# Expert rows added into DRAM by the scatter instead of stored in a slot each

## The chip, the cores and the metric

The kernel runs on one core of one Trainium2 chip. The metric is device time in microseconds of one execution; less is better. The core has a matrix engine (TensorE, PE), a vector engine (VectorE, DVE), a scalar engine (ScalarE, ACT), a general engine (GpSimd, POOL), a queue engine (SyncE, SP) that here only issues transfers, and 16 DMA engines that move all data.

## The reference

One layer of a diffusion backbone over 384 tokens of width 1024 (128 context, 256 latent): attention and convolution branches, then a mixture of experts, all float32. Only the second sub-layer and the end matter here:

```python
_, idx = lax.top_k(masked, TOP_K)            # 8 of 64 experts for each token
gates = jnp.sum(jax.nn.one_hot(idx, N_EXPERTS) * w[..., None], axis=1)
hid = jax.nn.silu(einsum('td,edf->tef', t, exp_w_gate)) * einsum('td,edf->tef', t, exp_w_up)
hid = hid * gates[:, :, None]
routed = jnp.einsum('tef,efd->td', hid, exp_w_down)
shared = (jax.nn.silu(t @ sh_w_gate) * (t @ sh_w_up)) @ sh_w_down
x = x + gate2 * (routed + shared)            # then y = rmsnorm(x, final_g)
```

384 tokens with 8 experts each make 3072 pairs of a token and an expert, 48 for an expert on average. A row of 1024 floats is 4 KB, and the three weights of one expert are 1 MB each.

## The kernel before

**Front** (0 to about 570 us): attention, convolution, projections, router. POOL writes the residual `x1` (L687) and the normed rows `h2_d` (L690) to DRAM. DVE computes the routing table `vals` (L1361 to L1381): for each expert and token the row's index to read, the row's index to write (8 times the token, plus the rank of the expert among the token's eight, which takes three scans), and the gate in two parts. The shared expert's output `shy` goes to DRAM as `sh_d` (L619); ACT waits for that (L1015).

**Loop over experts**, one step for each of 64 experts, unrolled by 8 and pipelined over about four steps:

- SP loads gate and up weights (L595) and down weights (L602) into six buffers `raw`, two experts deep. A gate or up buffer may be loaded again when DVE has read it (`glo_done`), a down buffer by `dlo_done`.
- POOL gathers the expert's rows `xg` from `h2_d` (L699, indirect DMA), with the list `ixt` that DVE makes (L1409). The instruction always names 128 rows; entries beyond the expert's own rows are out of bounds and move no row. Valid entries stand first, at partitions 0 upwards.
- ACT and DVE split each float32 weight into a high and a low part (L946 and L1438 for gate and up, L953 and L1444 for down), for three fast products in place of a slow one. PE turns the rows (8 transposes, L1563), then does 24 products for gate and up and 12 for down (L1553 to L1555).
- ACT copies the result to `ys` (L983, L984), two buffers in turn; it first waits until the scatter of two steps ago has landed (L982).
- POOL scatters `ys` (L708) to `y_d`, 3072 rows of 4 KB, one slot for each pair, so that nothing is added in DRAM.

In a step of POOL the gather for three steps ahead is issued first, then the scatter of three steps ago.

**End** (from 1226 us): SP waits for all scatters, then for each of 3 tiles of 128 tokens and 2 halves of the columns loads 8 slots per token (2 MB, L637) and the shared part (256 KB, L639), and `tg`, `fgr`, `tx` (gate vector, final gain, residual; L642 to L647). DVE adds the nine parts (L1507 to L1509), multiplies and adds (L1512, L1514). ACT sums squares (L1025) and takes the root (L1028), DVE scales (L1526), SP stores (L651).

Of the kernel before, what the change touches and what calls it, by code (L numbers as in the profile page):

```python
# [26 lines left out]
P = 128  # L27
# [108 lines left out]
def hybrid_step(nc, x_prompt, x_sample, cache_ckv, cache_krope, c, c_ctx, mod_w, mod_b, norm1_g, w_in,  # L136
# [11 lines left out]
    with ExitStack() as ctx:  # L148
# [91 lines left out]
        rrk = sb("rrk", [P, NT, NE], R + 6.75)  # L240
# [28 lines left out]
        ixt = sb("ixt", [P, UNROLL, 2], R + 8.25, I32)  # L269
# [6 lines left out]
        slots = [sb(f"slots{i}", [P, TOPK + 1, 512], A + 9 + 18 * i) for i in range(4)]  # L276
        tx = [sb(f"tx{i}", [P, D], A + 81 + 4 * i) for i in range(2)]
        tg = sb("tg", [P, 2, D], A + 89)
        tsum = [sb(f"tsum{i}", [P, D], A + 97 + 4 * i) for i in range(2)]
        fgr = sb("fgr", [P, D], A + 105)  # L280
        tjunk = sb("tjunk", [P, 512], A + 109)
        tout = [sb(f"tout{i}", [P, D], A + 113 + 4 * i) for i in range(2)]
# [5 lines left out]
        y_d = dram("y_d", [T * TOPK, D])  # L288
        sh_d = dram("sh_d", [P, NT, D])
# [13 lines left out]
        def cst_of(name, rows=P):  # L303
# [61 lines left out]
        slots_in, tx_in, tail_in = [sem(f"slots_in{i}") for i in range(4)], [sem(f"tx_in{i}") for i in range(2)], sem("tail_in")  # L365
        tsum_done, t2_done, tss_done, trv, tra, y_done = (
            sem(n) for n in ("tsum_done", "t2_done", "tss_done", "trv", "tra", "y_done"))
        y_out = [sem(f"y_out{i}") for i in range(2)]
# [125 lines left out]
        def _(sp):  # L494
# [124 lines left out]
            sp.dma_start(sh_d, shy[:, :, :]).then_inc(sh_out, 16)  # L619
# [3 lines left out]
            N = value(sp, last * UNROLL + UNROLL)  # L623
            sent = value(sp, (last * UNROLL + UNROLL) * 8)
            sp.wait_ge(rtab_done, 1)
            sp.wait_ge(dn_filled, N)
            sp.wait_ge(ys_done, N)
            for u in range(2):
                sp.wait_ge(scattered[u], sent)
            sp.wait_ge(sh_out, 16)  # L630
            sp.wait_ge(x1_out, 16)
            rows = y_d.rearrange("(t k) d -> t k d", k=TOPK)
            for n in range(2 * NT):
                t, b = n // 2, n % 2
                if n >= 4:
                    sp.wait_ge(tsum_done, n - 3)
                sp.dma_start(slots[n % 4][:, 0:TOPK, :],  # L637
                             rows[t * P:(t + 1) * P, :, 512 * b:512 * b + 512]).then_inc(slots_in[n % 4], 16)
                sp.dma_start(slots[n % 4][:, TOPK, :], sh_d[:, t, 512 * b:512 * b + 512]).then_inc(slots_in[n % 4], 16)  # L639
                if n == 0:  # L640
                    for cc in range(2):
                        sp.dma_start(tg[:, cc, :], mod_row(5, cc).partition_broadcast(P)).then_inc(tail_in, 16)  # L642
                    sp.dma_start(fgr[:, :], final_g.rearrange("(a n) -> a n", a=1).partition_broadcast(P)).then_inc(tail_in, 16)
                if b == 0:
                    if t >= 2:
                        sp.wait_ge(t2_done, 2 * (t - 1))
                    sp.dma_start(tx[t % 2][:, :], x1_d[:, t, :]).then_inc(tx_in[t % 2], 16)  # L647
            for t in range(NT):
                sp.wait_ge(y_done, t + 1)
                dst = y_prompt[0] if t == 0 else y_sample[0, (t - 1) * P:t * P, :]  # L650
                sp.dma_start(dst, tout[t % 2][:, :]).then_inc(y_out[t % 2], 16)  # L651
            for u in range(2):
                sp.wait_ge(y_out[u], 16 * ((NT + 1 - u) // 2))
# [4 lines left out]
        def _(pool):  # L658
# [27 lines left out]
            pool.wait_ge(x1_done, 2 * NT)  # L686
            pool.dma_start(x1_d, x1[:, :, :]).then_inc(x1_out, 16)  # L687
# [4 lines left out]
            def gather(i, k):  # L692
                j = i * UNROLL + k
                listed, turned = value(pool, j + 1), value(pool, j - 1)
                pool.wait_ge(rtab_done, 1)
                pool.wait_ge(list_done, listed)
                if from_step(j, 2):
                    pool.wait_ge(xt_filled, turned)
                pool.indirect_dma_start(xg[k % 2][:, :], None, h2_d,  # L699
                                        bass.IndirectOffsetOnAxis(ap=ixt[:, k % UNROLL, 0:1], axis=0),  # L700
                                        bounds_check=T - 1, oob_is_err=False).then_inc(gathered[k % 2], 16)

            def scatter(i, k):
                j = i * UNROLL + k
                filled = value(pool, j + 1)
                pool.wait_ge(rtab_done, 1)
                pool.wait_ge(ys_done, filled)
                pool.indirect_dma_start(y_d, bass.IndirectOffsetOnAxis(ap=ixt[:, k % UNROLL, 1:2], axis=0),  # L708
                                        ys[k % 2][:, :], None,
                                        bounds_check=TOPK * T - 1, oob_is_err=False).then_inc(scattered[k % 2], 16)  # L710
# [19 lines left out]
        def _(act):  # L730
# [285 lines left out]
            in_order(act, step)  # L1016


            for t in range(NT):
                for b in range(2):  # L1020
                    n = 2 * t + b
                    act.wait_ge(t2_done, n + 1)
                    if n:
                        act.wait_ge(tss_done, n)
                    act.activation(tjunk[:, :], tsum[t % 2][:, 512 * b:512 * b + 512], ACT.Square,  # L1025
                                   accum_out=stat[:, 16 + n:17 + n]).then_inc(tss_done, 1)
# [5 lines left out]
        def _(dve):  # L1032
# [330 lines left out]
            for t in range(NT):  # L1363
                ins = dve.tensor_tensor_scan(rrk[:, t, :], ones[:, 0:NE], rmsk[:, t, :], 0.0, ALU.mult, ALU.add)
            link(dve, "v", ins)
            link(dve, "v", dve.tensor_tensor(rrk[:, :, :], rrk[:, :, :], rmsk[:, :, :], ALU.subtract))
            link(dve, "v", dve.tensor_scalar(rgs[:, :, 0], token, float(TOPK), -float(NO_TOKEN), ALU.mult, ALU.add))
            link(dve, "v", dve.tensor_scalar(rgs[:, :, 1], token, -float(NO_TOKEN), None, ALU.add))
            per_token = [rgs[:, :, v:v + 1].to_broadcast([P, NT, NE]) for v in range(2)]
            dve.tensor_tensor(vals[:, :, 1, :], rrk[:, :, :], per_token[0], ALU.add)  # L1370
            dve.tensor_scalar(rtmp[:, :, :], rmsk[:, :, :], 0.0, None, ALU.mult)
            link(dve, "v", dve.tensor_tensor(rsc[:, :, :], rsc[:, :, :], rmsk[:, :, :], ALU.mult))
            dve.tensor_tensor(vals[:, :, 0, :], rtmp[:, :, :], per_token[1], ALU.add)
# [5 lines left out]
            link(dve, "v", dve.tensor_copy(vals[:, :, 2, :], rgate[:, :, :]))  # L1379
            dve.tensor_tensor(vals[:, :, 3, :], rgate[:, :, :], vals[:, :, 2, :].bitcast(F32), ALU.subtract)  # L1380
# [19 lines left out]
            def list_of(i, k):  # L1400
# [8 lines left out]
                dve.tensor_scalar(ixt[:, k % UNROLL, :], p[:, 0:2], float(NO_TOKEN), None, ALU.add)  # L1409
                dve.tensor_reduce(gsl[:, k % UNROLL:k % UNROLL + 1], p[:, 2:4], AX, ALU.add).then_inc(list_done, 1)  # L1410
# [86 lines left out]
            def summed(n):  # L1497

                t, b = n // 2, n % 2
                cols, cc, sl = slice(512 * b, 512 * b + 512), cond_of(t), slots[n % 4]  # L1500
                ts = tsum[t % 2][:, cols]
                dve.wait_ge(slots_in[n % 4], 32 * (n // 4 + 1))
                if n >= 4:
                    dve.wait_ge(tss_done, n - 3)
                    dve.wait_ge(y_done, t - 1)
                for w in (4, 2):
                    link(dve, "v", dve.tensor_tensor(sl[:, 0:w, :], sl[:, 0:w, :], sl[:, w:2 * w, :], ALU.add))  # L1507
                link(dve, "v", dve.tensor_tensor(ts, sl[:, 0, :], sl[:, 1, :], ALU.add))
                dve.tensor_tensor(ts, ts, sl[:, TOPK, :], ALU.add).then_inc(tsum_done, 1)  # L1509
                dve.wait_ge(tsum_done, n + 1)  # L1510
                dve.wait_ge(tail_in, 48)
                link(dve, "v", dve.tensor_tensor(ts, ts, tg[:, cc, cols], ALU.mult))  # L1512
                dve.wait_ge(tx_in[t % 2], 16 * (t // 2 + 1))
                dve.tensor_tensor(ts, ts, tx[t % 2][:, cols], ALU.add).then_inc(t2_done, 1)  # L1514

            def normed(t):

                dve.wait_ge(tss_done, 2 * t + 2)
                link(dve, "v", dve.tensor_tensor(stat[:, 54 + t:55 + t], stat[:, 16 + 2 * t:17 + 2 * t],
                                                 stat[:, 17 + 2 * t:18 + 2 * t], ALU.add))  # L1520
                dve.tensor_scalar(stat[:, 57 + t:58 + t], stat[:, 54 + t:55 + t], 1.0 / D, EPS, ALU.mult, ALU.add).then_inc(trv, 1)
# [7 lines left out]
            for n in range(2 * NT):
                summed(n)  # L1530
                if n >= 2 and n % 2 == 0:
                    normed(n // 2 - 1)
# [419 lines left out]
```

## Time and profile before

| | |
|---|---|
| median of 3 runs | 1294.45 us (1291.81 to 1297.4) |
| profiled execution, its own time | 1295.51 us |
| its span | 1293.7 us |
| PE / DVE / ACT / POOL busy | 87% / 83% / 62% / 16% |
| moved by DMA | 330.22 MB |
| mean granted TensorE clock | 0.942 |

The page has a strip of 40 slices of the span. The experts' loop is slices 19 to 37: PE, DVE and DMA show 8 or 9 tenths there at once. In the last three slices PE stands still and DMA goes on. The queue q1 carries what SP issues, q0 what POOL issues. The share given for a queue is the time of its packets divided by 16 engines' time in the window, so share x 16 x length is engine time.

### The profile page before, as it was taken

The numbers are of one execution on the slowest core, as the hardware profiler recorded it, in microseconds if no ns is written. First come the engines' busy times: TensorE is split into PE (matmuls) and PEld (weight loads), VectorE is DVE, ScalarE is ACT, GpSimd is POOL, SyncE is SP. The second block draws the span as 40 slices with busy tenths as digits, with TensorE's granted clock in tenths as the row PEclk, the third lists the DMA queues.
The fourth block names the chain that finished last, engine by engine and source line by source line (L and its number), as shares of the span: only waits on it lengthen the run. The fifth ranks groups of instructions, "written<-read, shape, count | busy, mean of one in ns | idle before, by whom it ended". The sixth has DMA issues, their size and how long they took to land.

```text
span 1293.7 us, 16924 instructions
## 1 busy us (share of the span) xinstructions
PE 1129.8 (87%) x5675; PEld 943.5 (73%) x5675; DVE 1068.6 (83%) x1454; ACT 798.3 (62%) x1006; POOL 210.9 (16%) x154
## 2 busy tenths in 40 slices
PE   3899999789889995788999999999999999999700
PEld 1599999654458984677888788888888888887500
DVE  2759999999976737557989999999999999898448
ACT  5453333567766513236878787788888888887401
POOL 1000000300000010011422122244323322231100
PEclk9799999889999998598999999999999999999955
DMA  8663456325536155337999999999999999998296
GB/s 306 181 159 107 137 163 165 110 87 164 163 101 227 66 197 207 124 135 294 370 355 356 368 348 356 357 374 354 358 356 354 361 365 363 350 368 330 93 343 242
DMA packets 124636, 330.22 MB, mean 255 GB/s; under 512 B 26181, under 2 KB 67560, under 8 KB 99623
## 3 DMA queue, kind: packets, MB, share of 16 engines
q1 hardware_dynamic: 102136, 294.65, 62.7%
q0 software_dynamic: 20144, 31.75, 6.8%
q10 hardware_dynamic: 2304, 3.15, 0.7%
q8 instruction: 30, 0.49, 0.2%
q14 instruction: 22, 0.18, 0.0%
HBM read 328.22 MB, written 43.24 MB: 287 GB/s over the span
## 4 chain that ended last, share of the span: by engine, by line
PE 45%; DMA 24%; DVE 21%; ACT 5%; issue 3%; SPq 1%; ACTq 0%; DVEq 0%; POOLq 0%
DMA raw<-in_exp_w_down_dram 18%; PE bank L1553 13%; PE bank L1555 13%; PE bank L1554 13%; DVE lgu L1438 4%; DVE lo L1040 3%; PE bank L1563 3%; DVE lo L1444 3%; ACT hi L953 3%; DVE zb L1141 2%; DMA raw<-in_mod_w_dram 2%; DVE mx L1216 1%; DMA raw<-in_w_out_dram 1%; DMA slots<-sh_d 1%; DVE slots L1507 1%
## 5 line engine op out<-in xcount | busy, mean ns | idle before, releaser
L1438 DVE TENSOR_TENSOR lgu<-raw,hgu 128x2048 fp32r<-128x2048 f32 x128 | 292.2, 2284 | 5.6 <-ACT hgu L946 5.6
L946 ACT ACTIVATE hgu<-raw 128x2048 fp32r<-128x2048 f32 x128 | 244.5, 1911 | 4.6 <-DMA sh_d<-shy 4.6
L1553 PE MATMUL bank<-hgu,xgh 128*128 128x512 f32 x512 | 206.5, 403 | 11.2 <-DVE lgu L1438 11.1
L1555 PE MATMUL bank<-hgu,xgl 128*128 128x512 f32 x512 | 201.4, 393 | 0.0
L1554 PE MATMUL bank<-lgu,xgh 128*128 128x512 f32 x512 | 200.1, 391 | 0.0
L1444 DVE TENSOR_TENSOR lo<-raw,hi 128x2048 fp32r<-128x2048 f32 x64 | 147.1, 2299 | 46.8 <-ACT hi L953 46.5
L1040 DVE TENSOR_TENSOR lo<-raw,hi 128x2048 fp32r<-128x2048 f32 (+2 forms) x65 | 142.1, 2192 | 51.0 <-ACT hi L740 51.0
L953 ACT ACTIVATE hi<-raw 128x2048 fp32r<-128x2048 f32 x64 | 122.8, 1919 | 66.8 <-DMA raw<-in_exp_w_down_dram 66.7
L740 ACT ACTIVATE hi<-raw 128x2048 fp32r<-128x2048 f32 (+2 forms) x65 | 118.8, 1834 | 42.0 <-DMA raw<-in_w_out_dram 21.1
L1141 DVE SCALAR_TENSOR_TENSOR zb<-zb,cwt 128x400 f32<-128x400 f32 x240 | 135.3, 628 | 0.6
L699 POOL DMA_INDIRECT xg<-h_d,ixt x64 | 66.1, 1033 | 419.6 <-DVE gsl L1410 415.9
L708 POOL DMA_INDIRECT y_d<-ys,ixt x64 | 117.6, 1837 | 56.0 <-ACT ys L984 36.2
L1553 PEld LDWEIGHTS bank<-hgu,xgh 128*128 128x128 f32 x512 | 96.8, 189 | 33.7 <-issue 15.5
L1555 PEld LDWEIGHTS bank<-hgu,xgl 128*128 128x128 f32 x512 | 96.6, 189 | 21.3
L1554 PEld LDWEIGHTS bank<-lgu,xgh 128*128 128x128 f32 x512 | 96.9, 189 | 18.5
L1553 PE MATMUL bank<-hi,hdh 128*128 128x512 f32 x256 | 106.5, 416 | 2.4 <-DVE hdl L1466 1.4
L1555 PE MATMUL bank<-hi,hdl 128*128 128x512 f32 x256 | 100.8, 394 | 0.0
L1554 PE MATMUL bank<-lo,hdh 128*128 128x512 f32 x256 | 99.6, 389 | 0.0
L1450 DVE TENSOR_TENSOR xgl<-bank,xgh 128x512 fp32r<-128x512 f32 x128 | 82.1, 684 | 6.7 <-ACT xgh L961 6.7
L1553 PE MATMUL bank<-hTh,hi 128*128 128x384 f32 x256 | 85.7, 335 | 0.0
L1554 PE MATMUL bank<-hTl,hi 128*128 128x384 f32 x256 | 85.6, 334 | 0.0
L1555 PE MATMUL bank<-hTh,lo 128*128 128x384 f32 x256 | 85.6, 334 | 0.0
(285 smaller groups left out, 2134.7 us busy)
## 6 DMA issues: line engine op xcount, KB each, us to landing
raw<-in_exp_w_gate_dram SPq DMA_DIRECT2D x64, 1024.0 KB, 13.2
raw<-in_exp_w_up_dram SPq DMA_DIRECT2D x64, 1024.0 KB, 9.1
raw<-in_exp_w_down_dram SPq DMA_DIRECT2D x64, 1024.0 KB, 12.5
raw<-in_mod_w_dram SPq DMA_DIRECT2D x24, 1024.0 KB, 5.2
slots<-y_d SPq DMA_DIRECT2D x6, 2048.0 KB, 15.1
raw<-in_w_in_dram SPq DMA_DIRECT2D x16, 512.0 KB, 5.4
raw<-in_w_in_dram SPq DMA_DIRECT2D x8, 1024.0 KB, 5.5
raw<-in_w_o_attn_dram SPq DMA_DIRECT2D x4, 1024.0 KB, 5.0
```

What stands on the lines that cost most here:

```text
L708: pool.indirect_dma_start(y_d, bass.IndirectOffsetOnAxis(ap=ixt[:, k % UNROLL, 1:2], axis=0), ys[k % 2][:, :], None, bounds_check=TOPK * T ...
L740: act.activation(hi[(i - NI) % NHL][:, 0:k * w], raw[(i - NI) % NRAW][:, 0:k * w], ACT.Copy).then_inc(hi_done, 1)
L946: act.activation(hgu[k % 2][:, :, w, :], src, ACT.Copy).then_inc(ghi_done, 1)
L953: act.activation(hi[s][:, :], raw[s][:, :], ACT.Copy).then_inc(dhi_done, 1)
L1040: dve.tensor_tensor(lo[(i - NI) % NHL][:, 0:k * w], raw[(i - NI) % NRAW][:, 0:k * w], hi[(i - NI) % NHL][:, 0:k * w].bitcast(F32), ALU.sub ...
L1141: ins = dve.scalar_tensor_tensor(out=dst, in0=src, scalar=wk, in1=dst, op0=ALU.mult, op1=ALU.add)
L1438: dve.tensor_tensor(lgu[k % 2][:, :, w, :], src, hgu[k % 2][:, :, w, :].bitcast(F32), ALU.subtract).then_inc(glo_done, 1)
L1444: dve.tensor_tensor(lo[s][:, :], raw[s][:, :], hi[s][:, :].bitcast(F32), ALU.subtract).then_inc(dlo_done, 1)
L1450: dve.tensor_tensor(xgl[k % 2][:, 4 * b:4 * b + 4, :], psum[2 + b][:, :].rearrange("p (k n) -> p k n", k=4), xgh[k % 2][:, 4 * b:4 * b + 4 ...
L1553: pe.matmul(out, ah, bh, start=first, stop=False)
L1554: pe.matmul(out, ah, bl, start=False, stop=False)
L1555: return pe.matmul(out, al, bh, start=False, stop=last)
```

## The change

The slots go. Two DRAM accumulators of 384 rows each take their place: even steps add into `acc0_d`, odd steps into `acc1_d`, by the scatter itself (`compute_op=ALU.add`). `acc0_d` begins as the shared expert's output, `acc1_d` as zeros that POOL writes. A scatter waits for the scatter of two steps ago, since both may add to the same row. The index to write is now the index to read, so the scans go. The end loads the two rows of each token; `fgr`, `tx` and `tg` are loaded before the last scatters have landed, into buffers that the last steps have freed.

```diff
-            sp.dma_start(sh_d, shy[:, :, :]).then_inc(sh_out, 16)
+            sp.dma_start(acc_d[0].rearrange("(t p) d -> p t d", p=P), shy[:, :, :]).then_inc(sh_out, 16)
...
-            for u in range(2):
-                sp.wait_ge(scattered[u], sent)
...
+            sp.dma_start(fgr[:, :], final_g.rearrange("(a n) -> a n", a=1).partition_broadcast(P)).then_inc(fgr_in, 16)
+            sp.wait_ge(glo_done, even2)
+            sp.dma_start(tx[:, :, :], x1_d).then_inc(tx_in, 16)
+            sp.wait_ge(dlo_done, even)
+            for cc in range(2):
+                sp.dma_start(tg[:, cc, :], mod_row(5, cc).partition_broadcast(P)).then_inc(tg_in, 16)
+            for u, rows in ((0, ta), (1, tb)):
                 sp.wait_ge(scattered[u], sent)
...
+                for t in range(NT):
+                    sp.dma_start(rows[:, t, :], acc_d[u][t * P:(t + 1) * P, :]).then_inc(acc_in[u][t], 16)
...
+            pool.memset(zero[:, :], 0.0).then_inc(zero_done, 1)
+            pool.wait_ge(zero_done, 1)
+            pool.dma_start(acc_d[1].rearrange("(p r) (h d) -> p (r h) d", p=P, h=2),
+                           zero[:, :].unsqueeze(1).to_broadcast([P, 2 * NT, 512])).then_inc(zero_out, 16)
             pool.dma_start(x1_d, x1[:, :, :]).then_inc(x1_out, 16)
...
             def scatter(i, k):
                 j = i * UNROLL + k
-                filled = value(pool, j + 1)
+                filled, earlier = value(pool, j + 1), value(pool, uses(i, k - 2) * 16)
                 pool.wait_ge(rtab_done, 1)
                 pool.wait_ge(ys_done, filled)
-                pool.indirect_dma_start(y_d, bass.IndirectOffsetOnAxis(ap=ixt[:, k % UNROLL, 1:2], axis=0),
-                                        ys[k % 2][:, :], None,
-                                        bounds_check=TOPK * T - 1, oob_is_err=False).then_inc(scattered[k % 2], 16)
+                if from_step(j, 2):
+                    pool.wait_ge(scattered[k % 2], earlier)
+                elif j == 0:
+                    pool.wait_ge(sh_out, 16)
+                else:
+                    pool.wait_ge(zero_out, 16)
+                pool.indirect_dma_start(acc_d[k % 2], bass.IndirectOffsetOnAxis(ap=ixt[:, k % UNROLL:k % UNROLL + 1], axis=0),
+                                        ys[k % 2][:, :], None, compute_op=ALU.add,
+                                        bounds_check=T - 1, oob_is_err=False).then_inc(scattered[k % 2], 16)
...
+            act.activation(stat[:, 63:64], stat[:, 48:49], ACT.Sqrt)
...
-            for t in range(NT):
-                ins = dve.tensor_tensor_scan(rrk[:, t, :], ones[:, 0:NE], rmsk[:, t, :], 0.0, ALU.mult, ALU.add)
...
+            dve.tensor_copy(vals[:, :, 3, :], rtmp[:, :, :])
...
+            def with_even(t):
+
+                dve.wait_ge(acc_in[0][t], 16)
+                link(dve, "v", dve.tensor_tensor(ta[:, t, :], ta[:, t, :], tg[:, cond_of(t), :], ALU.mult))
+                link(dve, "v", dve.tensor_tensor(ta[:, t, :], ta[:, t, :], tx[:, t, :], ALU.add))
+
+            def with_odd(t):
+
+                dve.wait_ge(acc_in[1][t], 16)
+                link(dve, "v", dve.tensor_tensor(tb[:, t, :], tb[:, t, :], tg[:, cond_of(t), :], ALU.mult))
+                dve.tensor_tensor(ta[:, t, :], ta[:, t, :], tb[:, t, :], ALU.add).then_inc(t2_done, 1)
+
+            def with_both(t):
+
+                for u in range(2):
+                    dve.wait_ge(acc_in[u][t], 16)
+                link(dve, "v", dve.tensor_tensor(ta[:, t, :], ta[:, t, :], tb[:, t, :], ALU.add))
+                link(dve, "v", dve.tensor_tensor(ta[:, t, :], ta[:, t, :], tg[:, cond_of(t), :], ALU.mult))
+                dve.tensor_tensor(ta[:, t, :], ta[:, t, :], tx[:, t, :], ALU.add).then_inc(t2_done, 1)
...
+            with_even(0)
+            with_even(1)
+            with_odd(0)
+            with_odd(1)
+            normed(0)
+            with_both(2)
+            normed(1)
+            normed(2)
```

## Rows read from the trace of the kernel before

**Rows 1.** Windows of the whole core: busy us and count per engine, clock, DMA share, GB/s.

```profile
900.00:1000.00 100.00, 100.00 (x510) 84.67 (x509) 95.82 (x104) 85.28 (x94) 30.60 (x20) 1.00 0.92 354
...
1213.00:1226.40 13.40, 9.02 (x38) 6.65 (x37) 3.44 (x4) 5.79 (x10) 1.94 (x3) 1.00 0.06 23
...
1229.78:1293.70 63.92, 0.00 (x0) 0.00 (x0) 42.45 (x48) 6.00 (x16) 0.00 (x0) 0.50 0.81 295
```

**Rows 2.** Chain that ended last, in the loop: start us, us, what it was.

```profile
700.27 1.84 DVE lo L1444
...
705.22 13.25 DMA raw<-in_exp_w_down_dram
...
841.32 1.84 DVE lo L1444
...
854.91 0.95 PE bank L1563 x8
...
1009.57 0.95 PE bank L1563 x8
...
1023.15 1.84 DVE lo L1444
...
1161.54 1.84 DVE lo L1444
```

**Rows 3.** DMA queue q0 in 700 to 850, then in 850 to 1019: packets, MB, share.

```profile
q0 software_dynamic: 4317, 6.85, 12.6%
...
q0 software_dynamic: 5118, 5.07, 8.9%
```

**Rows 4.** Last scatter, alone: q0 in 1226.3 to 1229.78, then windows of 0.3 us.

```profile
q0 software_dynamic: 144, 0.22, 16.5%
...
1227.80:1228.10 0.30, 0.00 (x0) 0.00 (x0) 0.00 (x0) 0.00 (x0) 0.00 (x0) 0.50 0.58 192
...
1228.70:1229.00 0.30, 0.00 (x0) 0.00 (x0) 0.00 (x0) 0.00 (x0) 0.00 (x0) 0.50 0.31 123
1229.00:1229.30 0.30, 0.00 (x0) 0.00 (x0) 0.00 (x0) 0.00 (x0) 0.00 (x0) 0.50 0.17 68
```

**Rows 5.** q0 in 377 to 380.3 (adding, L675), in 249 to 252 (plain, L669).

```profile
q0 software_dynamic: 64, 0.03, 12.6%
...
q0 software_dynamic: 64, 0.03, 5.6%
```

**Rows 6.** Scatter's landing in 700 to 850, and one `ys` fill with its scatter.

```profile
DMA to landing us min/median/max: 10.0/11.0/11.7
...
745.33 0.61 ACT L984 ACTIVATE ys<-bank 128x512 f32<-128x512 f32 x1
...
750.54 2.90 POOL L708 DMA_INDIRECT y_d<-ys,ixt  x1 [0.31 <-issue]
...
764.78 0.60 ACT L983 ACTIVATE ys<-bank 128x512 f32<-128x512 f32 x1
```

**Rows 7.** Chain that ended last, at the end.

```profile
1225.06 0.50 ACT ys L984
...
1226.38 3.19 DMA y_d<-ys,ixt
...
1234.05 17.75 DMA slots<-sh_d
...
1289.36 1.28 DVE tout L1526
```

**Rows 8.** Durations that the new end is built of: an issue, a sum, a store's landing.

```profile
1232.93 0.44 SPq L647 DMA_DIRECT2D tx<-x_d  x1
...
1284.89 0.69 DVE L1508 TENSOR_TENSOR tsum<-slots 128x512 f32<-128x512 f32 x1
...
out_dram<-tout SPq DMA_DIRECT2D x3, 512.0 KB, 2.6
```

**Rows 9.** Front: DVE before the positions arrive, POOL's third row write, ACT's wait for `sh_d`.

```profile
558.10 0.89 DVE L1385 SCALAR_TENSOR_TENSOR pos<-bank,rtmp 128x192 f32<-128x192 f32 x3 [2.15 <-PE bank L1816]
...
525.06 0.53 POOL L690 DMA_DIRECT2D h_d<-h2p  x1 [3.88 <-DVE h2p L1304]
...
588.84 1.91 ACT L946 ACTIVATE hgu<-raw 128x2048 fp32r<-128x2048 f32 x1 [4.61 <-DMA sh_d<-shy]
```

More of the change, by code:

```diff
@@ L239, in hybrid_step @@
         rsel = sb("rsel", [P, NT, NE], R + 6)
-        rrk = sb("rrk", [P, NT, NE], R + 6.75)
         rg8 = sb("rg8", [P, NT, NG, 8], R + 7.5)
@@ L268, in hybrid_step @@
         oh = [sb(f"oh{i}", [P, NT, P], R + 5.25 + 1.5 * i, F32R) for i in range(2)]
-        ixt = sb("ixt", [P, UNROLL, 2], R + 8.25, I32)
+        ixt = sb("ixt", [P, UNROLL], R + 8.25, I32)
         gsl = sb("gsl", [P, UNROLL], R + 8.375)
@@ L274, in hybrid_step @@
         hdl = [sb(f"hdl{i}", [P, FF], R + 14 + i, F32R) for i in range(2)]
[L276 to L279, printed above, removed]
+        tx = sb("tx", [P, NT, D], 0)
+        tg = sb("tg", [P, 2, D], 16)
+        ta = sb("ta", [P, NT, D], 32)
+        tb = sb("tb", [P, NT, D], A + 25)
+        zero = sb("zero", [P, 512], A + 125.25)
+        tout = sb("tout", [P, NT, D], 44)
+        tjunk = sb("tjunk", [P, D], A + 97)
         fgr = sb("fgr", [P, D], A + 105)
-        tjunk = sb("tjunk", [P, 512], A + 109)
-        tout = [sb(f"tout{i}", [P, D], A + 113 + 4 * i) for i in range(2)]
         sig_d = dram("sig_d", [16, P, T])
@@ L287, in hybrid_step @@
         mod_d = dram("mod_d", [2, 4 * D])
-        y_d = dram("y_d", [T * TOPK, D])
-        sh_d = dram("sh_d", [P, NT, D])
+        acc_d = [dram(f"acc{i}_d", [T, D]) for i in range(2)]
         def conv_slot(k):
@@ L363, in hybrid_step @@
         sh_out = sem("sh_out")
[L365 to L368, printed above, removed]
+        tx_in, tg_in, fgr_in, acc_in = sem("tx_in"), sem("tg_in"), sem("fgr_in"), [[sem(f"acc{i}_in{t}") for t in range(NT)] for i in range(2)]
+        zero_done, zero_out = sem("zero_done"), sem("zero_out")
+        t2_done, tss_done, trv, tra, y_done = (sem(n) for n in ("t2_done", "tss_done", "trv", "tra", "y_done"))
+        y_out = sem("y_out")
         def link(eng, key, ins):
@@ L618, in _ @@
             sp.wait_ge(shy_done, 2 * NT)
-            sp.dma_start(sh_d, shy[:, :, :]).then_inc(sh_out, 16)
+            sp.dma_start(acc_d[0].rearrange("(t p) d -> p t d", p=P), shy[:, :, :]).then_inc(sh_out, 16)
             last = in_order(sp, step)
-            N = value(sp, last * UNROLL + UNROLL)
+            even = value(sp, last * UNROLL + UNROLL - 1)
+            even2 = value(sp, (last * UNROLL + UNROLL - 1) * 2)
             sent = value(sp, (last * UNROLL + UNROLL) * 8)
             sp.wait_ge(rtab_done, 1)
-            sp.wait_ge(dn_filled, N)
@@ L627, in _ @@
-            sp.wait_ge(ys_done, N)
-            for u in range(2):
-                sp.wait_ge(scattered[u], sent)
[L630 to L647, printed above, removed]
@@ new lines, in _ @@
+            sp.wait_ge(x1_out, 16)
+            sp.wait_ge(sh_out, 16)
+            sp.dma_start(fgr[:, :], final_g.rearrange("(a n) -> a n", a=1).partition_broadcast(P)).then_inc(fgr_in, 16)
[5 more added lines that the diff above has]
+            for u, rows in ((0, ta), (1, tb)):
+                sp.wait_ge(scattered[u], sent)
+                for t in range(NT):
+                    sp.dma_start(rows[:, t, :], acc_d[u][t * P:(t + 1) * P, :]).then_inc(acc_in[u][t], 16)
@@ L650, in _ @@
                 dst = y_prompt[0] if t == 0 else y_sample[0, (t - 1) * P:t * P, :]
-                sp.dma_start(dst, tout[t % 2][:, :]).then_inc(y_out[t % 2], 16)
-            for u in range(2):
-                sp.wait_ge(y_out[u], 16 * ((NT + 1 - u) // 2))
+                sp.dma_start(dst, tout[:, t, :]).then_inc(y_out, 16)
+            sp.wait_ge(y_out, 16 * NT)
             sp.wait_ge(cks_out, 32)
@@ L699, in gather @@
                 pool.indirect_dma_start(xg[k % 2][:, :], None, h2_d,
-                                        bass.IndirectOffsetOnAxis(ap=ixt[:, k % UNROLL, 0:1], axis=0),
+                                        bass.IndirectOffsetOnAxis(ap=ixt[:, k % UNROLL:k % UNROLL + 1], axis=0),
                                         bounds_check=T - 1, oob_is_err=False).then_inc(gathered[k % 2], 16)
@@ L1015, in _ @@
             act.wait_ge(sh_out, 16)
-            in_order(act, step)
-            for t in range(NT):
[L1020 to L1026, printed above, removed]
+            last = in_order(act, step)
+            sent = value(act, (last * UNROLL + UNROLL) * 8)
+            act.activation(stat[:, 63:64], stat[:, 48:49], ACT.Sqrt)
+            act.wait_ge(rtab_done, 1)
+            for u in range(2):
+                act.wait_ge(scattered[u], sent)
+            for t in range(NT):
+                act.wait_ge(t2_done, t + 1)
+                if t:
+                    act.wait_ge(tss_done, t)
+                act.activation(tjunk[:, :], ta[:, t, :], ACT.Square, accum_out=stat[:, 16 + t:17 + t]).then_inc(tss_done, 1)
                 act.wait_ge(trv, t + 1)
@@ L1361, in _ @@
             dve.wait_ge(mask_done, 1)
-            for t in range(NT):
-                ins = dve.tensor_tensor_scan(rrk[:, t, :], ones[:, 0:NE], rmsk[:, t, :], 0.0, ALU.mult, ALU.add)
[L1365 to L1370, printed above, removed]
+            link(dve, "v", dve.tensor_scalar(rgs[:, :, 0], token, -float(NO_TOKEN), None, ALU.add))
             dve.tensor_scalar(rtmp[:, :, :], rmsk[:, :, :], 0.0, None, ALU.mult)
             link(dve, "v", dve.tensor_tensor(rsc[:, :, :], rsc[:, :, :], rmsk[:, :, :], ALU.mult))
-            dve.tensor_tensor(vals[:, :, 0, :], rtmp[:, :, :], per_token[1], ALU.add)
+            dve.tensor_tensor(vals[:, :, 0, :], rtmp[:, :, :], rgs[:, :, 0:1].to_broadcast([P, NT, NE]), ALU.add)
+            dve.tensor_copy(vals[:, :, 3, :], rtmp[:, :, :])
             link(dve, "v", dve.tensor_reduce(rsum[:, :], rsc[:, :, :], AX, ALU.add))
@@ L1378, in _ @@
                                                     op0=ALU.mult, op1=ALU.mult))
-            link(dve, "v", dve.tensor_copy(vals[:, :, 2, :], rgate[:, :, :]))
-            dve.tensor_tensor(vals[:, :, 3, :], rgate[:, :, :], vals[:, :, 2, :].bitcast(F32), ALU.subtract)
+            link(dve, "v", dve.tensor_copy(vals[:, :, 1, :], rgate[:, :, :]))
+            dve.tensor_tensor(vals[:, :, 2, :], rgate[:, :, :], vals[:, :, 1, :].bitcast(F32), ALU.subtract)
             link(dve, "v", dve.tensor_scalar(rtmp[:, :, :], rmsk[:, :, :], -1000.0, 1000.0, ALU.mult, ALU.add))
@@ L1408, in list_of @@
                     dve.wait_ge(scattered[k % 2], uses(i, k - UNROLL) * 16)
-                dve.tensor_scalar(ixt[:, k % UNROLL, :], p[:, 0:2], float(NO_TOKEN), None, ALU.add)
-                dve.tensor_reduce(gsl[:, k % UNROLL:k % UNROLL + 1], p[:, 2:4], AX, ALU.add).then_inc(list_done, 1)
+                dve.tensor_scalar(ixt[:, k % UNROLL:k % UNROLL + 1], p[:, 0:1], float(NO_TOKEN), None, ALU.add)
+                dve.tensor_reduce(gsl[:, k % UNROLL:k % UNROLL + 1], p[:, 1:3], AX, ALU.add).then_inc(list_done, 1)
             onehot(0, 0)
@@ L1494, in _ @@
             in_order(dve, step)
[L1497 to L1514, printed above, removed]
+            def with_even(t):
+                dve.wait_ge(acc_in[0][t], 16)
+                link(dve, "v", dve.tensor_tensor(ta[:, t, :], ta[:, t, :], tg[:, cond_of(t), :], ALU.mult))
+                link(dve, "v", dve.tensor_tensor(ta[:, t, :], ta[:, t, :], tx[:, t, :], ALU.add))
@@ new lines, in with_odd @@
+            def with_odd(t):
[3 more added lines that the diff above has]
+            def with_both(t):
+                for u in range(2):
+                    dve.wait_ge(acc_in[u][t], 16)
+                link(dve, "v", dve.tensor_tensor(ta[:, t, :], ta[:, t, :], tb[:, t, :], ALU.add))
+                link(dve, "v", dve.tensor_tensor(ta[:, t, :], ta[:, t, :], tg[:, cond_of(t), :], ALU.mult))
+                dve.tensor_tensor(ta[:, t, :], ta[:, t, :], tx[:, t, :], ALU.add).then_inc(t2_done, 1)
@@ L1516, in normed @@
             def normed(t):
[L1518 to L1521, printed above, removed]
+                dve.wait_ge(tss_done, t + 1)
+                dve.tensor_scalar(stat[:, 57 + t:58 + t], stat[:, 16 + t:17 + t], 1.0 / D, EPS, ALU.mult, ALU.add).then_inc(trv, 1)
@@ L1522, in normed @@
                 dve.wait_ge(tra, t + 1)
                 link(dve, "v", dve.reciprocal(stat[:, 60 + t:61 + t], stat[:, 60 + t:61 + t]))
-                if t >= 2:
-                    dve.wait_ge(y_out[t % 2], 16 * (t // 2))
-                dve.scalar_tensor_tensor(out=tout[t % 2][:, :], in0=tsum[t % 2][:, :], scalar=stat[:, 60 + t:61 + t],
+                dve.scalar_tensor_tensor(out=tout[:, t, :], in0=ta[:, t, :], scalar=stat[:, 60 + t:61 + t],
                                          in1=fgr[:, :], op0=ALU.mult, op1=ALU.mult).then_inc(y_done, 1)
[L1529 to L1532, printed above, removed]
@@ L1533, in _ @@
-            normed(NT - 1)
+            dve.wait_ge(fgr_in, 16)
+            dve.wait_ge(tx_in, 16)
+            dve.wait_ge(tg_in, 32)
+            with_even(0)
[6 more added lines that the diff above has]
+            normed(2)
         @block.tensor
```

## Prediction

> **What bounds the kernel now.** I read the windows of the whole core first, to see which part of the span is which. In the loop PE is full (100 of 100 us) and DMA stands at 0.92 beside it. After the last product PE does nothing, and for 64 us DMA is at 0.81 with DVE next [rows 1]. So there is a loop in which two resources are nearly full, and an end that hangs on transfers and sums.
>
> Next the chain, to see which of the two resources ends a step. From 854.91 to 1009.57 it runs through the products alone: 16 steps in 154.7 us, 9.67 us each. From 700.27 to 841.32 (14 steps) and from 1023.15 to 1161.54 (14 steps) it runs, every second step, through a load of down weights of some 13 us and the splits behind it: 10.08 and 9.89 us a step [rows 2]. Such stretches make up some 36 steps, those with PE as the bound 18; another five or six, just ahead of the first DMA stretch, are PE's too, since the buffers are then full of early loads. What differs is the number of rows: the queue q0 moved 6.85 MB in the first DMA stretch and 5.07 MB in the one where PE bounds [rows 3]. By 4 KB a row and the length of the stretches that is 56 and 35 rows in each gather and each scatter. The loads of weights are the same. So it is the row traffic that tips the loop from PE to DMA.
>
> How can so few rows count, 0.4 MB beside 3 MB? The last scatter, which runs alone, shows it: 0.22 MB are 53 rows, and 16.5% of 16 engines over 3.48 us is 9.2 us, 0.17 us a row. Spread over 16 engines that is 4 rows deep, 0.7 us. But the transfer runs from before 1228.1 to 1229.3, its share falling from 0.58 to 0.17 [rows 4]: a few engines carry 8 rows (1.3 us), the others fewer or none. Valid rows stand at the low partitions, and the low partitions belong to the same engines. The Trainium skill says so in "DMA: Bandwidth & Descriptors", section The descriptor swizzle: engines 0 to 7 serve partitions 0 to 63, four consecutive ones at a time; the rows agree. So with about 36 to 64 rows the fullest engine carries 8 of the gather and 8 of the scatter in each step, 2.5 to 2.7 us beside its sixteenth of 3 MB, and every weight load waits for its slowest engine. An engine with no rows has that time free, which the mean share hides.
>
> **The change part by part.**
>
> *The end.* Now: last `ys` filled at 1225.56, span's end at 1293.7, 68.1 us [rows 7, 1]. New, from the same point: 0.8 to the scatter's issue, 3.2 for its landing [rows 7], 1.4 more because it adds (below): 5.4. First load of 512 KB: issue 0.4, landing 2.6 [rows 8]: 3.2 with the wait. The six loads bring 3.1 MB; at the 295 GB/s of the present end [rows 1] one comes every 1.8 us, while DVE spends 2.6 us on each, so none is late after the first. DVE on 1024 columns takes 1.28 us (the scaling in rows 7; a sum of 512 takes 0.69 [rows 8]): two tiles with even, two with odd, 8 operations, 10.2; then scaling tile 0 with its small steps 1.9, three operations on tile 2 3.9, scaling tiles 1 and 2 3.8: 19.8. ACT's sums of squares lie beside, and the table for the root is loaded early. The store ends 3.1 after the last scaling, as now (1290.64 to 1293.7). Sum 31.5, against 68.1: **36.5 us less**, give or take 3. Where it comes from: 12.6 MB of slots become 3.1 MB, DVE's sums of nine parts become one, and 3 MB of `x1`, gates and gain are loaded in the drain, where DMA stands at 0.06 [rows 1]. If that cover fails (they queue beside the last two scatters), the price is 1 to 2 us.
>
> *The adding scatter.* No row of the old kernel shows an indirect add. The nearest is POOL's own adding of the modulation rows (L675): 32 pieces of 1 KB with their completions took 12.6% x 16 x 3.3 = 6.65 us of engine time, where the same number of plain ones (L669) took 5.6% x 16 x 3 = 2.7 us [rows 5]. That is 0.12 us more for each 1 KB. For a 4 KB row the bounds are: 0.12 (all of it fixed) and 0.48 (all of it by the byte). Below 0.12 there would have to be something that hides a second read of the same 4 KB, which alone has the row's price of 0.16 to 0.17 [rows 4]; as the engine's other traffic also reads 4 KB for every 4 KB that it writes, I see no cover. I take **0.18**: one more read and a little, nearer to the low end because the sixteen 1 KB pieces came at once out of one partition's row and were in each other's way.
>
> The Trainium skill, "Collectives: The Full Stack", section Why ReduceScatter is half of AllGather, says that the add in the DMA engine costs no time itself and the second source read halves the rate. By that rule an adding row costs 0.16 more, and the sum below would be some 7 us smaller; the rows 5 ask for more than a doubling, so trace and rule don't quite agree.
>
> Where it lies: on the fullest engine, 8 x 0.18 = 1.44 us a step. In the 36 DMA steps that is on the path; some have fewer than 36 rows, so I take 1.33 on average: 48. In the 18 steps where PE bounds, with 35 rows on average, the engine has some slack (their mix of depths gives about 9.3 us against 9.67) and the adding part is about 1.1: 0.75 a step is left over, 13.5. In the five or six before the first DMA stretch the early loads last until they are used up: 2.5. The last three scatters fall in the drain. **Sum 64 us more.** With 0.12 it would be 40, with 0.48 it would be 170.
>
> *The new wait on POOL* (scatter of two steps ago). Behind it are the gathers. But ACT fills `ys` only once that same scatter has landed, so POOL's wait is over when the older wait is. Nothing, as long as landing itself is in time: a scatter lands 11.0 us after its issue; one issued at 750.54 (its `ys` was full at 745.94, it came behind a gather) lands at 761.5, and the next fill of that buffer is at 764.78 [rows 6]. 3.3 us are free; the landing grows by 1.4, the two steps between by 2.9.
>
> *The front.* DVE's three scans and four small operations go, one copy comes. DVE stands idle for 2.15 us right after them, for positions from PE [rows 9], so that gives nothing. POOL writes 1.5 MB of zeros ahead of `x1` and the rows; at 0.17 us for 4 KB that is 4 us of all engines, while the third row write is issued only at 525.06 and its reader comes after 545. Nothing. `acc0_d` is written in 4 KB pieces instead of 12 KB, and ACT waits for it, 4.6 us now [rows 9]: up to 0.3 more. The list's one column instead of two: nothing.
>
> **Sum**: 1295.5 (that execution's own time) - 36.5 + 64 + 0.3 = 1323.3. It stands 1 us above the median of the runs: **1322**.
>
> **Rivals.**
>
> *The loop doesn't follow its fullest engine.* If the add were spread over all engines, or the other engines' idle time could take it, a step would grow by 48 x 0.18 / 16 = 0.54 where DMA bounds and hardly elsewhere, 20 to 26 us in all: 1280 to 1285, **faster**. Fully hidden, with the end's gain alone: 1259. For it: the mean share of 0.92 to 0.93 is not far from that of a full machine. Against: the length of the last scatter, and the switch between the stretches at equal GB/s. It decides if an adding row costs the fullest engine less than 0.1 us.
>
> *The add is much dearer than a second read.* By the byte as in rows 5: 0.3 to 0.48 a row gives 107 to 170 us, 1365 to 1430. Against: the crowding at one partition, which a scatter from 128 partitions doesn't have.
>
> *The landing becomes the bound.* From 14.3 us on (plus twice the step's growth) ACT waits for `ys`, PE for its banks, and each further us costs half a us a step, 30 us in the whole loop: 1325 to 1360. For it: nothing but the 3.3 us of slack.
>
> **Chances.** Forecast (1302 to 1352) 0.63; not by the fullest engine, or an add cheaper than 0.1: 0.22; dearer than 1352: 0.11; landing: 0.04. Below 1283 lie the larger part of the second case, 0.11; above 1352, with part of the landing case, 0.12. The range is 1283 to 1352; the likeliest case alone has 1302 to 1352. About half a per cent is what a measurement of this kernel can tell from no change, 6.5 us: faster by more than that 0.17, within it 0.09, slower 0.74.
>
> **What would show it.** End: from the last `ys` to the end 31 to 33 us. Loop: steps of 11 us or more where they were 10.08, and no stretch left at 9.67 with 35 rows; a chain that goes through weight loads longer than 13 us; the last scatter, alone, longer by 1.4 us and deeper than its neighbours. Waits of ACT's `ys` for a scatter would speak for the landing, POOL's share should hardly change. I am wrong if the loop's steps stay near 9.8, or if the last scatter takes as long as now.

## Result and profile after

The changed kernel takes 1325.15 us (median of 4 runs, 1322.85 to 1326.5) against 1293.7 us (4 runs) before: 1.0229 times, 95% interval 1.02 to 1.0257. It is slower, by 31 us, and 3 us above the forecast of 1322. Its profiled execution has a span of 1324.7 us.

First the two stages. A scatter is POOL's line L708 before and L707 after; the row of that line gives the number, the least, median and largest ns, and the first and last start. Before, then after:

```profile
L708 POOL DMA_INDIRECT y_d<-ys,ixt x64: 961/1016/4831, 620.3 to 1226.4; - x64
```

```profile
L707 POOL DMA_INDIRECT acc_d<-ys,ixt x64: 1542/1586/5411, 621.1 to 1295.4; - x64
```

From the first to the last scatter it took 606.1 us and takes 674.3: the loop lost 68.2. From the last scatter to the end of the span it took 67.3 and takes 29.3: the end gained 38.0. The front lost 0.8. The sum is 31.0, the difference of the two spans.

The chain that ended last, after, answers [rows 2]: start, us, what.

```profile
651.65 1.84 DVE lo L1439
...
880.98 1.83 DVE lo L1439
...
896.14 0.95 PE bank L1561 x8
905.81 0.95 PE bank L1561 x8
915.47 0.95 PE bank L1561 x8
...
1047.97 1.84 DVE lo L1439
...
1076.35 15.34 DMA raw<-in_exp_w_down_dram
...
1226.88 1.84 DVE lo L1439
```

Twenty steps from 651.65 to 880.98 take 11.47 us each, sixteen from 1047.97 to 1226.88 take 11.18, where the old stretches had 10.08 and 9.89. The spacing of 9.67, PE's own, is left only in a few pairs of steps with few rows. The weight loads on the chain last 15 us, not 13. Windows of the whole core (busy us and count of PE, PEld, DVE, ACT, POOL; clock, DMA share, GB/s) answer [rows 1]:

```profile
700.00:850.00 150.00, 134.56 (x651) 111.44 (x649) 121.14 (x132) 105.77 (x120) 34.02 (x26) 0.97 0.89 319
...
1019.00:1180.00 161.00, 145.79 (x721) 121.30 (x720) 133.97 (x148) 116.81 (x131) 40.01 (x28) 0.99 0.87 317
...
1294.60:1324.70 30.10, 0.00 (x0) 0.00 (x0) 17.83 (x20) 5.34 (x12) 1.54 (x1) 0.52 0.49 166
```

PE was full in the loop and is now at 0.90. The mean DMA share didn't rise to 1: it fell from 0.92 [rows 1] to 0.89 and 0.87. A reader who looks only at means sees a kernel in which nothing is full any more.

The granted clock was 1.00 in all of the old loop and is 0.97 to 0.99 in these windows. That is mostly time in which PE would have waited anyway, but not all. Twice the chain runs through products at the lower of the clock's two levels (1.2 GHz, where 2.4 is the other), each time after PE had stood waiting for a split of weights (3.15 us, and 3.46 at 1000.03): 0.43 us from one product to the next, where it is 0.23 otherwise. PE's timeline with its wait in brackets, then chain and windows, for the first of the two; the last window belongs to the second:

```profile
885.62 0.47 PE L1551 MATMUL bank<-hgu,xgh 128*128 128x512 f32 x1 [3.15 <-DVE lgu L1433]
```

```profile
888.63 0.43 PE bank L1552
889.05 0.43 PE bank L1553
889.48 0.25 PE bank L1551
889.73 0.23 PE bank L1552
```

```profile
880.00:890.00 10.00, 6.85 (x29) 5.55 (x28) 9.02 (x10) 8.65 (x10) 0.65 (x1) 0.83 0.75 275
890.00:900.00 10.00, 10.00 (x52) 8.44 (x51) 9.42 (x11) 8.53 (x11) 4.80 (x3) 1.00 0.93 340
...
1000.00:1010.00 10.00, 9.96 (x34) 8.02 (x35) 8.81 (x10) 6.84 (x8) 2.62 (x2) 0.73 0.88 337
```

Over both places, 9 and 12 products, that is 4.4 us, the most that the clock can have cost of the loop's 68. It follows from PE's waits: where the add is taken away (e1) or the rows are spread (e3), the loop has 1.00.

The end, in order of time on the chain, answers [rows 7]:

```profile
1295.42 8.17 DMA acc_d<-ys,ixt
1303.61 3.96 DMA tb<-acc_d
1307.66 1.24 DVE tb L1501
...
1316.78 1.23 DVE ta L1510
...
1320.35 1.28 DVE tout L1518
```

### The profile page after: what moved, and what is told of

Its sections match the earlier page's. It is cut to its first block, busy times and chain, and to the rows that moved or that the text cites. A ratio compares the mean times of both kernels' runs of the same rounds, so it can differ in the third digit from the quotient of the medians.

```text
span 1324.7 us, 16883 instructions
## 1 busy us (share of the span) xinstructions
PE 1148.9 (87%) x5675; PEld 952.7 (72%) x5675; DVE 1042.7 (79%) x1421; ACT 794.1 (60%) x1001; POOL 216.9 (16%) x156
## 3 DMA queue, kind: packets, MB, share of 16 engines
q10 hardware_dynamic: 2304, 3.15, 0.7%
## 4 chain that ended last, share of the span: by engine, by line
DMA 34%; PE 32%; DVE 23%; ACT 6%; issue 4%; SPq 1%; ACTq 0%; DVEq 0%; POOLq 0%
DMA raw<-in_exp_w_down_dram 29%; PE bank L1551 10%; PE bank L1553 9%; PE bank L1552 9%; DVE lgu L1433 6%; DVE lo L1439 4%; ACT hi L952 4%; DVE lo L1041 3%; DVE zb L1142 2%; DMA raw<-in_mod_w_dram 2%; PE bank L1561 1%; DMA raw<-in_w_out_dram 1%; DVE mx L1217 1%; DVE pr L1226 1%; ACT hi L739 1%
## 5 line engine op out<-in xcount | busy, mean ns | idle before, releaser
L1551 PE MATMUL bank<-hgu,xgh 128*128 128x512 f32 x512 | 212.8, 416 | 57.9 <-DVE lgu L1433 57.9
L1553 PE MATMUL bank<-hgu,xgl 128*128 128x512 f32 x512 | 207.7, 406 | 0.0
L1552 PE MATMUL bank<-lgu,xgh 128*128 128x512 f32 x512 | 206.4, 403 | 0.0
L1551 PEld LDWEIGHTS bank<-hgu,xgh 128*128 128x128 f32 x512 | 100.8, 197 | 86.5 <-issue 66.9
L707 POOL DMA_INDIRECT acc_d<-ys,ixt x64 | 120.4, 1882 | 53.7 <-ACT ys L983 27.0
L1553 PEld LDWEIGHTS bank<-hgu,xgl 128*128 128x128 f32 x512 | 100.2, 196 | 22.8
L1552 PEld LDWEIGHTS bank<-lgu,xgh 128*128 128x128 f32 x512 | 100.8, 197 | 20.1
```

Of the source, the lines that this page charges most:

```text
L707: pool.indirect_dma_start(acc_d[k % 2], bass.IndirectOffsetOnAxis(ap=ixt[:, k % UNROLL:k % UNROLL + 1], axis=0), ys[k % 2][:, :], None, co ...
L1551: pe.matmul(out, ah, bh, start=first, stop=False)
L1552: pe.matmul(out, ah, bl, start=False, stop=False)
L1553: return pe.matmul(out, al, bh, start=False, stop=last)
```

## Experiments

Loop means the time from the first to the last scatter, end the time from the last scatter to the end of the span, both from the row of the scatter's line in that run, as above. The runs e1 and e4 leave additions out and so don't compute the layer; they only measure. Times are medians; the kernel before had 1294.69 us beside e1 to e4 and 1296.43 beside e5 to e8.

### Taking the add away (e1)

```diff
-                                        ys[k % 2][:, :], None, compute_op=ALU.add,
+                                        ys[k % 2][:, :], None,
```

> The changed kernel with compute_op taken out of the scatter: rows are stored over each other in the two accumulators, so the additions are left out; waits, buffers, list and end stay. Theory F (the second read of each added row, on the engine that carries most rows): the loop goes back to the old one (first to last scatter 606 us against 674 in the changed kernel), the end keeps its gain; 1325 less 68 is 1257 us. Theory W (the scatter's new wait, or two buffers' worth of serial scatters, slows the loop): stays at 1325.

Measured 1254.58 us, loop and end from this row of L707:

```profile
L707 POOL DMA_INDIRECT acc_d<-ys,ixt x64: 961/1016/4835, 619.7 to 1226.0; - x64
```

The loop is 606.3 us, within 0.2 of the old one, with the new wait, the two accumulators and the new list in place. So the whole growth of 68 us goes with the add. Without it the rest of the change is worth 40 us (1294.69 to 1254.58).

### Half of the adds (e4)

```diff
-                                        ys[k % 2][:, :], None, compute_op=ALU.add,
+                                        ys[k % 2][:, :], None, **({"compute_op": ALU.add} if k % 2 == 0 else {}),
```

> The changed kernel, adding only in even steps; odd steps store plainly (their additions are left out). The loads of a pair of steps share their queues. Theory F: half of the loop's growth of 68 us, 1325 - 34 = 1291 us, 1285 to 1297, since the queue averages over the pair. Theory W, if it is the wait on both accumulators: 1325.

Measured 1289.48 us. The row of L707 runs from 619.9 to 1259.2:

```profile
L707 POOL DMA_INDIRECT acc_d<-ys,ixt x64: 1001/1577/5432, 619.9 to 1259.2; - x64
```

639.3 us, 33.2 more than before, where half of 68.2 is 34.1. The cost goes by the number of adds.

### Where the rows lie (e2, e3, e6)

The list of an expert's rows is made by comparing each row's rank among the expert's rows with the constant `iota`; partition p takes the row whose rank equals entry p. A permuted constant puts the same rows on other partitions and changes nothing else. Which partitions share an engine I took from the Trainium skill, "DMA: Bandwidth & Descriptors", section The descriptor swizzle: four consecutive partitions go to one engine, the next four to the next, over eight engines for partitions 0 to 63 and the other eight for 64 to 127. The three runs below agree with it. They move rows between groups of four partitions; whether such a group shares only its engine, or some other path too, they don't separate.

Spread, for e2 on the kernel before and e3 on the changed one:

```diff
-             "iota": np.broadcast_to(i[None, :], (P, P))}
+             "iota": np.broadcast_to((16 * (i % 4 + 4 * (i // 32 % 2)) + 8 * (i // 64) + i // 4 % 8)[None, :], (P, P))}
```

> The kernel before, with only the constant iota permuted, so that the list puts an expert's rows on all 16 engines in turn (48 rows: 3 deep) and not on the low partitions (8 deep). Same bytes, same instructions. Theory F: the stretches at 10.08 and 9.89 us a step fall to PE's 9.67: 36 steps, 18 x 0.41 + 18 x 0.22 = 11 us less, 1283 us. Theory M (the loop follows the mean load of the engines, or the bytes): no change, 1294 us.

> The changed kernel with the same permuted iota. Theory F: an engine carries 3 to 4 gathers at 0.16 and 3 to 4 adds at 0.33 beside 24 pieces of weights at 0.31: 9.3 us a step, under PE's 9.67; the whole growth of 68 us goes, and the 11 us of e2 with it: 1325 - 79 = 1246 us, 1245 to 1255. Theory M: no change, 1325 us.

Crowded, for e6 on the changed kernel:

```diff
-             "iota": np.broadcast_to(i[None, :], (P, P))}
+             "iota": np.broadcast_to((8 * (8 * (i // 64) + i // 4 % 8) + i % 4 + 4 * (i // 32 % 2))[None, :], (P, P))}
```

> The changed kernel with iota permuted the other way: ranks 0 to 7 on the first engine, 8 to 15 on the second, so that every expert with 8 rows or more loads one engine 8 deep; the bytes are the same. Theory F: the experts with fewer than 36 rows, which went at 10.06 to 10.8 us a step, now cost the 11.4 of the others; by the blocks of eight steps of the changed kernel that is 10.7 + 4.7 + 1.4 + 2.2 + 5 = 24 us more, 1349 us. Theory M (mean load, bytes): 1325.

Measured: e2 1280.66 us (0.9883 times the kernel before, 0.9854 to 0.9913), e3 1243.25 (0.9587, 0.9558 to 0.9616), e6 1360.94 (1.0496). The scatter's row of e2, e3 and e6:

```profile
L708 POOL DMA_INDIRECT y_d<-ys,ixt x64: 964/1058/4830, 618.3 to 1211.3; - x64
```

```profile
L707 POOL DMA_INDIRECT acc_d<-ys,ixt x64: 1542/3548/5417, 621.8 to 1214.8; - x64
```

```profile
L707 POOL DMA_INDIRECT acc_d<-ys,ixt x64: 1542/1586/5416, 621.9 to 1332.5; - x64
```

Loops of 593.0, 593.0 and 710.6 us. With the rows spread, adding costs the loop nothing: e3's loop is as long as e2's. (POOL's own time for a scatter is longer in e3, 3.5 us in the median where e2 has 1.1; no run shows why, and the loop doesn't feel it.) Windows of e3 show what bounds it:

```profile
700.00:850.00 150.00, 150.00 (x765) 127.02 (x764) 143.71 (x155) 127.73 (x141) 57.88 (x30) 1.00 1.01 371
850.00:1019.00 169.00, 169.00 (x856) 142.81 (x855) 161.45 (x177) 144.53 (x157) 68.60 (x36) 1.00 0.96 356
```

PE is full throughout. The DMA share passes 1, so the records that it adds up must overlap; the engines move 371 GB/s where the changed kernel moved 319 in its 0.89. The engines and the bytes of a step are the same; what differs is which partitions hold the rows.

The start of every eighth scatter gives the us for a step, over blocks of eight (rows: mean of the experts, counted from the reference's routing of the given inputs):

| steps | rows | before | after | e2, e3 | e6 |
|---|---|---|---|---|---|
| 0 to 7 | 60.0 | 9.93 | 10.85 | 9.50, 9.51 | 11.20 |
| 8 to 15 | 56.4 | 10.19 | 11.40 | 9.67, 9.68 | 11.72 |
| 16 to 23 | 59.5 | 9.92 | 11.45 | 9.67, 9.67 | 11.62 |
| 24 to 31 | 27.2 | 9.45 | 10.06 | 9.67, 9.66 | 11.64 |
| 32 to 39 | 37.8 | 9.67 | 10.81 | 9.67, 9.68 | 11.70 |
| 40 to 47 | 45.9 | 9.81 | 11.23 | 9.68, 9.67 | 11.61 |
| 48 to 55 | 54.6 | 9.90 | 11.13 | 9.65, 9.66 | 11.63 |

In e6, where every expert loads one engine 8 deep, steps after the first block, which starts on early loads, take 11.6 to 11.7 us whether there are 27 rows or 60. The number of rows no longer matters; the depth on one engine does. That is against every reading by the mean share or by bytes. The expected time fell 12 us short: I had taken 11.4 us, from blocks of the changed kernel, for the price of full depth. By the routing each of those blocks holds one to three experts with fewer than 36 rows, which load no engine 8 deep; that fits the difference but no run isolates it. Part of it is the first block, which grew by 0.35 a step here and for which I had added nothing.

### The end (e5, e7, e8)

The last scatter's 8.17 us was no part of the forecast (4.6). e5 lets SP wait for both accumulators before it loads a row:

```diff
+            for u in range(2):
+                sp.wait_ge(scattered[u], sent)
             for u, rows in ((0, ta), (1, tb)):
-                sp.wait_ge(scattered[u], sent)
```

> The changed kernel; SP waits for the last two scatters before it loads any row of the accumulators. If the long landing of the last scatter (8.2 us) comes from the 1.5 MB of loads beside it, it lands in 4.6 to 5.5 us, the first sum starts some 3 us later than now, and none waits after it: 1325 to 1327. If the landing is the add's own (descriptors, one read after another), it stays at 8 and the end grows by 5 us: 1330.

Measured 1326.49 us. A line of e5's chain, and DVE's timeline (start, us, what, and in brackets what it waited for before):

```profile
1294.12 5.99 DMA acc_d<-ys,ixt
```

```profile
1303.52 1.23 DVE L1496 TENSOR_TENSOR ta<-ta,tg 128x1024 f32<-128x1024 f32 x1 [14.40 <-DMA ta<-acc_d]
1304.78 1.22 DVE L1497 TENSOR_TENSOR ta<-ta,tx 128x1024 f32<-128x1024 f32 x1
```

Alone the scatter lands in 6.0 us, so 2.2 of the 8.2 were the 1.5 MB of row loads beside it. That is above the 4.6 to 5.5 expected, and 1.4 over what the prediction gave it. The windows say what it does (here only the last two columns, share and GB/s, matter):

```profile
1295.50:1296.00 0.50, 0.00 (x0) 0.00 (x0) 0.00 (x0) 0.00 (x0) 0.16 (x1) 0.50 0.00 0
1296.00:1296.50 0.50, 0.00 (x0) 0.00 (x0) 0.00 (x0) 0.00 (x0) 0.00 (x0) 0.50 0.77 67
...
1299.00:1299.50 0.50, 0.00 (x0) 0.00 (x0) 0.00 (x0) 0.00 (x0) 0.00 (x0) 0.50 0.29 57
1299.50:1300.00 0.50, 0.00 (x0) 0.00 (x0) 0.00 (x0) 0.00 (x0) 0.00 (x0) 0.50 0.01 0
```

Nothing moves until 1.9 us after the issue (at least 1.4 before: issue 1226.38, first traffic after 1227.8, [rows 7, 4]). In the first half us a share of 0.77, the time of 12 engines, moves only 67 GB/s, while 0.29 later moves 57: the first adds of this burst take longer than the later ones. As a whole 53 rows need 3.5 us, where they needed at most 1.5 [rows 4]. Two things thus cancel in the changed kernel: the loads of even rows hold the last scatter up, and DVE uses that time for the even rows. e5 undoes both, the first sum starts 9.4 us after the scatter's issue and not 4.9, none waits after it, and the total is within 1.3 us, which the runs can't tell from nothing.

e7 moves the loads of `fgr`, `tx` and `tg` out of the drain, behind the even scatters' wait:

```diff
-            sp.dma_start(fgr[:, :], final_g.rearrange("(a n) -> a n", a=1).partition_broadcast(P)).then_inc(fgr_in, 16)
             sp.wait_ge(glo_done, even2)
-            sp.dma_start(tx[:, :, :], x1_d).then_inc(tx_in, 16)
             sp.wait_ge(dlo_done, even)
-            for cc in range(2):
-                sp.dma_start(tg[:, cc, :], mod_row(5, cc).partition_broadcast(P)).then_inc(tg_in, 16)
             for u, rows in ((0, ta), (1, tb)):
                 sp.wait_ge(scattered[u], sent)
+                if u == 0:
+                    sp.dma_start(fgr[:, :], final_g.rearrange("(a n) -> a n", a=1).partition_broadcast(P)).then_inc(fgr_in, 16)
+                    sp.dma_start(tx[:, :, :], x1_d).then_inc(tx_in, 16)
+                    for cc in range(2):
+                        sp.dma_start(tg[:, cc, :], mod_row(5, cc).partition_broadcast(P)).then_inc(tg_in, 16)
```

> The changed kernel with fgr, tx and tg loaded at the end again (after the wait for the even scatters, ahead of the rows), not in the drain: 3 MB more between the last scatter and the first sum. At 0.3 MB a us that is 10 us, of which the last scatter's landing covers some 3: 1325 + 6 to 9 = 1332. If DVE's sums were what bounds the end, it would stay at 1325.

Measured 1333.12 us, 8 more than the changed kernel. Its first row tile lands late:

```profile
1294.54 13.37 DMA ta<-acc_d
```

So of the 38 us that the end gained, about 8 come from loading early. The rest is left for the smaller loads and the shorter sums, which no run separates. e8 is e3 with e5's edit:

> e3 (spread rows, adding) with the wait of e5: what e5 does to the end, on a loop that PE bounds: 1243 to 1245 if the landing was held up by the loads, 1248 if not.

Measured 1244.96 us against e3's 1243.25: e5's answer once more. The last scatter, now about 4 deep and with no row loads beside it, lands in 4.56 us:

```profile
1211.93 4.56 DMA acc_d<-ys,ixt
```

The best of all these is e3, 1243.25 us, 51 us under the kernel before and 82 under the changed one.

## Why the prediction was right, point by point

**The bound.** Right. The step of a DMA stretch follows the engine with most rows: e2 takes the 10.08 and 9.89 down to 9.67 by moving rows alone, e6 takes every block but the first to 11.6 or 11.7. The rival that the loop doesn't follow its fullest engine falls with e3 and e6. What the old loop lost to its fullest engine can be checked too: e2 was to gain 11 us, and its loop gained 13.

**The price of an adding row.** 0.18 us. The queue q0 in 700 to 850, first e1 (no add), then e3 (all add, and PE the bound):

```profile
q0 software_dynamic: 4321, 6.85, 12.5%
```

```profile
q0 software_dynamic: 4593, 7.08, 20.4%
```

e1: 0.125 x 16 x 150 = 300 us for 1672 rows, 0.179 us each. e3: 490 us for 1729 rows, 0.283 each. Half are gathers; if they take e1's 0.179, an adding row takes about 0.387 by this estimate, 0.21 more. The same for the changed kernel:

```profile
q0 software_dynamic: 3928, 6.08, 16.7%
```

401 us for 1484 rows, 0.270 each, an adding row 0.361, 0.18 more. The size was right. The rule of the Trainium skill ("Collectives: The Full Stack", section Why ReduceScatter is half of AllGather), that the price is that of a second read, agrees with this: 0.18 to 0.21 more where a row costs 0.179. [rows 5] had made me doubt it, needlessly. The rival of an add much dearer than a second read falls.

**The sum of the loop**, 64 against a measured 68.2. In blocks 8 to 23 and 40 to 55 the growth is 1.21, 1.53, 1.42 and 1.23 a step, 1.35 on average, where I had 1.33; that is 43.1 us for 32 steps. For the steps at PE's pace I had 0.75 a step, 13.5 in all; blocks 24 to 39 grew by 0.61 and 1.14, 14.0. That this fits so well is partly luck: both stretches at half clock fall there, up to 4.4 us that the sum had at nothing. The last seven steps grew by 3.7. The term that was mis-sized is the one for the first steps: I had 2.5 us, on the ground that early loads cover them, and block 0 to 7 grew by 0.92 a step, 7.4 us. It has 60 rows a step, and the chain runs through weight loads from 634.59 on, where before they began at 664.61; the first scatter starts at 621.1, so the early loads cover one or two steps and not five or six. From the two chains, after and before:

```profile
634.59 15.10 DMA raw<-in_exp_w_down_dram
```

```profile
664.61 13.21 DMA raw<-in_exp_w_down_dram
```

**The end.** Forecast 31.5 us from the last `ys` (filled at 1294.6) to the end of the span, measured 30.1. Two errors nearly cancel. The last scatter lands 3.6 us later than said, and DVE waits 2.4 us for rows in two places where I had none. The first sum starts 2.9 us earlier, since the even scatter had landed by itself, and DVE's work behind it, 19.8 by the forecast, is 18.9 without those waits. From DVE's timeline, the waits in brackets:

```profile
1300.31 1.22 DVE L1495 TENSOR_TENSOR ta<-ta,tg 128x1024 f32<-128x1024 f32 x1 [9.90 <-DMA ta<-acc_d]
...
1304.10 1.23 DVE L1495 TENSOR_TENSOR ta<-ta,tg 128x1024 f32<-128x1024 f32 x1 [1.30 <-DMA ta<-acc_d]
...
1307.66 1.23 DVE L1501 TENSOR_TENSOR tb<-tb,tg 128x1024 f32<-128x1024 f32 x1 [1.08 <-DMA tb<-acc_d]
```

**The new wait and the landing.** The whole trace shows one row of waits for a landed scatter by ACT, in the whole loop:

```profile
ACT ys L982 <- DMA acc_d<-ys,ixt: 3.2, 2, 1.9
```

Two waits, 3.2 us together. The slack was thin, as said, and nearly held. POOL's own wait shows no cost: e1 has it too, and its loop is as long as the old one. The rival of the landing as the bound doesn't hold.

**The front.** Nothing was forecast but 0.3 us; the first scatter starts 0.8 later. The seven other runs of this form of the front have it between 617.3 and 621.9, so this is not to be told from nothing.

**The total.** By spans the loop is 4.2 us over its term, the end 1.5 us better and the front 0.5 worse: 3.2 in sum, as measured. The mechanism was right and so were the two large terms; that the total is as close as 3 us owes something to errors of opposite sign.

## What to carry to other kernels

Before rows are scattered or gathered by a list, ask which DMA engines its valid entries fall on. Here a list filled from partition 0 put up to 64 rows on half of the engines, and the weight loads beside it waited for the fullest. Spreading the ranks costs one constant, and it made the add in DRAM free here. An adding row took about twice the engine time of a plain one, so weigh it by the depth on the fullest engine and not by the mean share.

## What the runs showed of the hardware

- A step's length with 27 and with 60 rows is the same (11.64 and 11.62 us in e6) if the fullest engine has 8 rows in both.
- An adding scatter takes POOL 1.54 us to issue at the least, a plain one 0.96 (rows of L707 in the changed kernel and e1). It was hidden here.
- A row of 4 KB takes an engine 0.18 us plain and 0.36 to 0.39 adding (estimates from the rows of q0 in e1, the changed kernel and e3).
- PE ran some products at half clock behind waits of 3.15 and 3.46 us (granted clock 0.83 in 880 to 890 and 0.73 in 1000 to 1010 of the changed kernel).
- The adding scatter of 53 rows starts moving later and slowly: with nothing beside it it lands in 5.99 us at 8 deep and in 4.56 at about 4 deep, where the plain one took 3.19 at 8 deep [rows 7]. With row loads beside it, it took 8.17.
- The mean DMA share of a window passes 1 (1.01 in e3): it adds records that overlap. A share of 0.92 with 354 GB/s [rows 1] was not the limit; 371 GB/s with PE full was had from the same engines.
